# Order of the attention's matmuls on TensorE, and where a sample's own heads are picked

## The chip, the cores and the metric

The kernel runs on one core of a Trainium2 chip. The metric is the device time of one execution in microseconds. All arithmetic is in 32-bit floats. PE is TensorE (PEld its weight loads), DVE is VectorE, ACT ScalarE, POOL GpSimd, SP the engine that issues most loads. PSUM has eight banks of 512 columns here, `ps[:, bank, :]`.

## What is computed

One inference step of a two-layer decoder, for a prompt of 1024 tokens and for 8 sample sequences of 8 new tokens each. Layer 1 holds the part in question, stick-breaking attention with 12 heads of 64 channels. Cut to this part, the reference is:

```python
def stick_breaking(q, k, v, bias, q_pos, k_pos):
    z = einsum('bqhd,bkhd->bhqk', q, k) * 64 ** -0.5 + bias
    mask = k_pos < q_pos
    log_keep = where(mask, log_sigmoid(-z), 0)
    log_after = cumsum(log_keep, axis=3, reverse=True) - log_keep
    a = where(mask, exp(log_sigmoid(z) + log_after), 0)
    return einsum('bhqk,bkhd->bqhd', a, v)

mix_p = sb_prompt(qp, kp, vp, bias)
mix_s = sb_sample(qs, ks, vs, bias, past_k[page_table], past_v[page_table])
```

The prompt attends to itself, in blocks of 128 queries. Each sample attends to 2048 past positions, kept in 16 pages of 128, and to its own 8 new ones. Cross-attention, projections, a gated convolution network and the other layer stand before and behind.

## The kernel before

Every engine runs its own program, written by hand, and waits on semaphores. Layer 1's attention is in `pe_att` (L1040), `act_att` (L1231), `dve_att` (L1334), with loads in `sp_att` (L978) and `pool_att` (L946). All of them walk the same list `SEQ_ATT`, which mixes two kinds of steps: 64 sample steps s0 to s63 (8 samples of 8 groups of two pages) and 49 prompt steps p0 to p48. A prompt unit is a pair of heads and a block t of 128 queries; t goes 3, 0, 2, 1, 7, 4, 6, 5 for each of the 6 pairs, 48 units. Unit u sees (t + 1) * 128 keys, in chunks of at most 512: two chunks for t of 4 and more, else one. A stretch of the list reads p20 s24 s25 p21 s26 p22 s27 s28 p23 s29 s30 p24 s31 p25 s32 p26 p27 s33 p28.

**A prompt unit.** `prompt_scores(u, c)` (matmul L1140) makes the scores of both heads of chunk c in banks 3 and 4, the same two for both chunks; for the second chunk it waits until the sigmoids of the first are through. ACT's `prompt_breaks` (L1276) makes the sigmoids into `bp_s`. DVE's `prompt_left` (L1396, L1398, L1400) makes stick products of the whole unit, one head after the other. One prompt step later PE's `prompt_turn(u, c, h)` (L1148) transposes the weights, up to four 128x128 blocks of one head into one bank; ACT's `prompt_turned` (L1283) copies them to `bp_at`; `prompt_use(u, c)` (L1166) multiplies them with the values into bank 7. It is put on the list `waiting`, which `flush()` empties: at the next step, where another chunk comes, or at once when a half of a head pair ends. After the last block of a head pair, `pair_turn` (L1060) transposes the next pair's queries and keys.

**A sample step m.** `scores(m)` (L1082) multiplies queries and turned keys into bank 5; ACT's `breaks` (L1249, L1251) makes two sigmoids, DVE's `left_of` (L1367, L1370) the stick products in `s_brk`. `key_turn(m + 1, c)` (L1070), three of four transposes each, turns the next keys, and ACT's `keys` (L1243) copies them to `k_t`. `turn_weights(m - 1)` (L1096) transposes the weights of the step before; ACT's `weights` (L1257) copies them to `a_t`. `use(m - 2)` (L1113) multiplies weights and values, summing in bank 6 over a sample's eight groups. ACT's program has in each sample step: two sigmoids, three copies of keys, one copy of weights, in this order.

**Banks.** Transposes and outputs (`key_turn`, `turn_weights`, `prompt_turn`, `pair_turn`, `outputs`) use banks 0 to 2 in turn, in the order that `ring_order` writes down. `slot()` waits until the copy of the job three places earlier is done, counted by `evac`.

**A sample's end.** Bank 6 then holds 96 rows (three groups of 4 heads x 8 queries) by 256 columns (4 heads x 64), of which each row needs its own head's 64. DVE's `own_heads` (L1376) multiplies bank 6 with a mask three times, into a 96x768 `s_out` that is zero but for the own heads. PE's `outputs` (L1126) gathers the heads with six matmuls against `query_of`; ACT copies the 128x48 result to `o_raw` (L1266) and rounds it into `act_hi` (L1268); DVE's L1384 makes the rest. `use` of a sample's first group waits until DVE has read bank 6 of the sample before.

**Loads.** SP's program has, per group, the value loads, which wait for `use` four groups earlier, and then the key loads two groups ahead, which wait for the third `key_turn` of their buffer's last group. POOL loads the prompt's queries, keys and values of the next head pair.

Of the kernel before, what the change touches and what calls it, by code (L numbers as in the profile page):

```python
# [26 lines left out]
P = 128  # L27
# [40 lines left out]
def build(nc, A, O, scratch):  # L68
    es = ExitStack()
    with es:  # L70
# [90 lines left out]
        s_out = r("s_out", [96, MIX])  # L161
# [878 lines left out]
        def pe_att(pe):  # L1040
# [60 lines left out]
            def use(G):  # L1101
                b, g = G // NGR, G % NGR
                pe.wait_ge(evac, RING["w", G] + 1)
                pe.wait_ge(bs_v[G % 4], 32 * (G // 4 + 1))
                if g == 0:
                    pe.wait_ge(bs_vn, 16 * (b + 1))
                if g == 0 and b:

                    pe.wait_ge(bs_o, 3 * b)
                for j in range(2):  # L1110
                    for c in range(3):
                        rows = slice(32 * c, 32 * c + 32)
                        last = pe.matmul(ps[rows, 6, 0:256], a_t[:, G % 2, j, rows], pv_ring[G % 4][:, j, c * 256:(c + 1) * 256],  # L1113
                                         start=(g == 0 and j == 0), stop=(g == NGR - 1 and j == 1), skip_group_check=True)
                if g == 0:
                    for c in range(3):
                        rows = slice(32 * c, 32 * c + 32)
                        last = pe.matmul(ps[rows, 6, 0:256], a_new[:, rows], v_new[:, c * 256:(c + 1) * 256],
                                         start=False, stop=False, skip_group_check=True)
                last.then_inc(bs_av, 1)  # L1120

            def outputs(b):
                pe.wait_ge(bs_o, 3 * b + 3)
                bank = slot("o", b)
                for a in range(NPAIR):
                    last = pe.matmul(ps[:, bank, a * NQ:(a + 1) * NQ], s_out[:, a * P:(a + 1) * P], query_of[0:96, :],  # L1126
                                     start=True, stop=True, skip_group_check=True)
                last.then_inc(bs_mt, 1)
# [61 lines left out]
            for kind, m in SEQ_ATT:  # L1190
                if kind == "s":
                    more = m + 1 < NG_S
                    scores(m)
                    if more:
                        key_turn(m + 1, 0)
                    flush()
                    if more:
                        key_turn(m + 1, 1)
                    if m >= 2:
                        use(m - 2)  # L1200
                    if more:
                        key_turn(m + 1, 2)
# [4 lines left out]
                else:  # L1207
                    if m < NBU:
                        prompt_scores(m, 0)
                    flush()  # L1210
                    if m:
# [3 lines left out]
                    if m < NBU and len(spans(BU[m][1])) > 1:  # L1215
                        prompt_scores(m, 1)
# [14 lines left out]
        def act_att(act):  # L1231
# [30 lines left out]
            def outputs(b):  # L1262
# [3 lines left out]
                act.activation(o_raw[:, :], ps[:, RING["o", b] % RT, 0:NPAIR * NQ], ACT.Copy).then_inc(evac, 1)  # L1266
# [37 lines left out]
            for kind, m in SEQ_ATT:  # L1304
# [11 lines left out]
                else:  # L1316
                    if m < NBU:
                        prompt_breaks(m, 0)
                    if m:
                        prompt_turned(m - 1, 0)  # L1320
                    if m < NBU and len(spans(BU[m][1])) > 1:
                        prompt_breaks(m, 1)
# [11 lines left out]
        def dve_att(dve):  # L1334
# [37 lines left out]
            def own_heads(b):  # L1372

                dve.wait_ge(bs_av, (b + 1) * NGR + 4)
                for c in range(3):
                    dve.tensor_tensor(s_out[:, c * 256:(c + 1) * 256].rearrange("p (h d) -> p h d", d=HD),  # L1376
                                      ps[0:96, 6, 0:256].rearrange("p (h d) -> p h d", d=HD),
                                      head12[:, 4 * c:4 * c + 4].unsqueeze(2).broadcast_to([96, 4, HD]),
                                      ALU.mult).then_inc(bs_o, 1)
# [29 lines left out]
            for kind, m in SEQ_ATT:  # L1409
                if ready:  # L1410
                    prompt_out(ready.pop())
                if kind == "s":
# [3 lines left out]
                    if m >= 9 and m % NGR == 1:  # L1416
                        own_heads(m // NGR - 1)
# [6 lines left out]
            own_heads(NB - 1)  # L1424
# [806 lines left out]
```

## Time and profile before

| | |
|---|---|
| time, three runs | 3217.12, 3222.2, 3223.3 us; median 3222.2 |
| profiled execution | 3219.72 us |
| its span, first to last instruction | 3218.2 us |
| PE, PEld busy | 3006.1 us (93%), 2676.4 us (83%) |
| DVE, ACT, POOL busy | 1724.5 us (54%), 1075.8 us (33%), 93.4 us (3%) |
| mean granted TensorE clock | 0.969 |

The span leaves out the little that lies before the first and behind the last instruction. The clock is the share of full speed that the chip granted. In a row of the timeline the first number is the start in microseconds from the span's start, the second the length from the first start to the last end of the merged instructions. Matmuls overlap in the pipeline, so the time that a group takes of TensorE is read from its start to the next group's start. A product or score of 32-bit floats is two instructions per matmul in the counts, a transpose one.

### The profile page before, as it was taken

How to read it: one execution, taken by the hardware profiler on the slowest of the kernel's cores; microseconds unless marked ns; L12 is line 12 of the kernel's file. 1: busy time of each engine (PE TensorE's matmuls, PEld its weight loads, DVE VectorE, ACT ScalarE, POOL GpSimd, SP SyncE). 2: the span in 40 equal slices, each digit the busy share in tenths (PEclk: the TensorE clock that was granted, in tenths of full speed). 3: DMA queues.
4: the chain of work that ended last, by engine and by line, in shares of the span. 5: the costliest groups of instructions: out<-in, count | busy, mean ns of one | idle time of the engine just before them, and what ended most of it. 6: DMA issues, size and time to landing. Idle time of an engine off the chain costs nothing.

```text
span 3218.2 us, 51557 instructions
## 1 busy us (share of the span) xinstructions
PE 3006.1 (93%) x20232; PEld 2676.4 (83%) x20232; DVE 1724.5 (54%) x2542; ACT 1075.8 (33%) x1793; POOL 93.4 (3%) x161
## 2 busy tenths in 40 slices
PE   6996799999999999899975989999999999999997
PEld 6995699999999999799964555555999999999996
DVE  4116324666666666730032666666236666666666
ACT  5223314222222222422243666666032222222221
POOL 0010000000000000000000000000000000000000
PEclk8998899999999999899997999999999999999998
DMA  4122211111111111222216666656301111111101
GB/s 132 53 97 79 64 40 33 40 39 39 59 39 39 39 39 58 75 87 81 94 54 222 224 207 222 217 191 209 109 27 40 44 54 39 39 39 41 57 26 67
DMA packets 190505, 269.74 MB, mean 84 GB/s; under 512 B 9672, under 2 KB 138334, under 8 KB 190396
## 3 DMA queue, kind: packets, MB, share of 16 engines
q1 hardware_dynamic: 171984, 201.68, 19.1%
q0 software_dynamic: 17632, 66.17, 6.3%
q8 instruction: 80, 1.31, 0.2%
q10 hardware_dynamic: 780, 0.34, 0.0%
q14 instruction: 29, 0.24, 0.0%
HBM read 242.70 MB, written 32.14 MB: 85 GB/s over the span
## 4 chain that ended last, share of the span: by engine, by line
PE 85%; DVE 7%; ACT 4%; DMA 2%; issue 1%; ACTq 0%; SPq 0%; POOL 0%; DVEq 0%; POOLq 0%
PE ps L329 23%; PE ps L330 23%; PE ps L331 23%; PE ps L1070 3%; PE ps L438 2%; PE ps L1140 2%; PE ps L1113 2%; PE ps L1166 2%; PE ps L1082 2%; DVE x L1947 1%; DVE left L1398 1%; ACT bp_s L1276 1%; PE ps L1148 1%; DMA pk_raw<-in_cache_sb_k_dram 1%; DVE bp_s L1400 1%
## 5 line engine op out<-in xcount | busy, mean ns | idle before, releaser
L329 PE MATMUL ps<-act_hi,w_hi 128*128 128x370 f32 x2112 | 701.5, 332 | 1.4 <-DVE act_lo L473 1.4
L1947 DVE TENSOR_TENSOR x<-x,ps 128x512 f32<-128x512 f32 (+1 forms) x792 | 538.9, 687 | 305.4 <-PE ps L331 304.5
L330 PE MATMUL ps<-act_lo,w_hi 128*128 128x370 f32 x2112 | 700.8, 332 | 0.0
L331 PE MATMUL ps<-act_hi,w_lo 128*128 128x370 f32 x2112 | 698.8, 331 | 0.0
L329 PE MATMUL ps<-w_hi,act_hi 128*128 128x256 f32 (+1 forms) x1800 | 507.3, 282 | 5.7 <-DVE w_lo L325 2.0
L330 PE MATMUL ps<-w_lo,act_hi 128*128 128x256 f32 (+1 forms) x1800 | 506.7, 282 | 0.0
L331 PE MATMUL ps<-w_hi,act_lo 128*128 128x256 f32 (+1 forms) x1800 | 505.2, 281 | 0.0
L329 PEld LDWEIGHTS ps<-act_hi,w_hi 128*128 128x128 f32 x2112 | 398.1, 188 | 5.7 <-DVE act_lo L473 1.7
L330 PEld LDWEIGHTS ps<-act_lo,w_hi 128*128 128x128 f32 x2112 | 397.9, 188 | 2.0
L331 PEld LDWEIGHTS ps<-act_hi,w_lo 128*128 128x128 f32 x2112 | 397.5, 188 | 0.0
L325 DVE TENSOR_TENSOR w_lo<-w_raw,w_hi 128x2048 fp32r<-128x2048 f32 x73 | 167.3, 2292 | 350.5 <-ACT w_hi L321 350.5
L329 PEld LDWEIGHTS ps<-w_hi,act_hi 128*128 128x128 f32 (+1 forms) x1800 | 330.7, 184 | 6.6 <-issue 2.3
L330 PEld LDWEIGHTS ps<-w_lo,act_hi 128*128 128x128 f32 (+1 forms) x1800 | 331.0, 184 | 0.0
L331 PEld LDWEIGHTS ps<-w_hi,act_lo 128*128 128x128 f32 (+1 forms) x1800 | 331.0, 184 | 0.0
L329 PE MATMUL ps<-d_hi,g_hi 128*128 128x512 f32 (+1 forms) x792 | 310.7, 392 | 17.9 <-DVE d_lo L1882 17.9
L330 PE MATMUL ps<-d_lo,g_hi 128*128 128x512 f32 (+1 forms) x792 | 310.0, 391 | 0.0
L331 PE MATMUL ps<-d_hi,g_lo 128*128 128x512 f32 (+1 forms) x792 | 309.9, 391 | 0.0
L1914 ACT ACTIVATE g_hi<-cv_u 128x1024 fp32r<-128x1024 f32 x44 | 46.6, 1060 | 610.0 <-DVE cv_u L1961 610.0
L321 ACT ACTIVATE w_hi<-w_raw 128x2048 fp32r<-128x2048 f32 x73 | 139.0, 1904 | 161.6 <-PE ps L331 145.9
L1904 ACT ACTIVATE up_g<-ps 128x1110 f32<-128x1110 f32 x44 | 48.4, 1099 | 431.0 <-PE ps L331 431.0
L329 PEld LDWEIGHTS ps<-d_hi,g_hi 128*128 128x128 f32 (+1 forms) x792 | 144.9, 183 | 50.8 <-issue 18.9
L331 PEld LDWEIGHTS ps<-d_hi,g_lo 128*128 128x128 f32 (+1 forms) x792 | 144.8, 183 | 36.6
(281 smaller groups left out, 3596.7 us busy)
## 6 DMA issues: line engine op xcount, KB each, us to landing
pk_raw<-in_cache_sb_k_dram SPq DMA_DIRECT2D x128, 384.0 KB, 3.6
w_raw<-in_w_up_dram SPq DMA_DIRECT2D x88, 512.0 KB, 4.8
d_raw<-in_w_down_dram POOLq DMA_DIRECT2D x44, 512.0 KB, 3.7
projected<-stage POOLq DMA_DIRECT2D x13, 1024.0 KB, 5.2
pv_hi<-in_cache_sb_v_dram SPq DMA_DIRECT2D x32, 384.0 KB, 4.0
pv_lo<-in_cache_sb_v_dram SPq DMA_DIRECT2D x32, 384.0 KB, 4.0
pv_raw<-in_cache_sb_v_dram SPq DMA_DIRECT2D x32, 384.0 KB, 4.3
pv_own<-in_cache_sb_v_dram SPq DMA_DIRECT2D x32, 384.0 KB, 4.1
```

The lines of the kernel that those rows point to most:

```text
L321: act.activation(w_hi[:, par], w_raw[:, :, :], ACT.Copy).then_inc(wh_ok, 1)
L325: dve.tensor_tensor(w_lo[:, par], w_raw[:, :, :], w_hi[:, par].bitcast(F32), ALU.subtract).then_inc(w_ok, 1)
L329: pe.matmul(out, ahi, bhi, start=first, stop=False, **kw)
L330: pe.matmul(out, ahi, blo, start=False, stop=False, **kw)
L331: return pe.matmul(out, alo, bhi, start=False, stop=last, **kw)
L438: last = pe.matmul(out, src(t, k), diag[0:ROWS[t], t, 0:ROWS[t]], start=True, stop=True, skip_group_check=True)
L1070: last = pe.transpose(ps[:, bank, (2 * u + j) * P:(2 * u + j + 1) * P], pk_raw[:, 2 * (G % 2) + j, a * P:(a + 1) * P], ident[:, :])
L1082: last = pe.matmul(ps[32 * j:32 * j + 32, 5, 0:2 * P], qb[:, b, 2 * j + r, :], k_t[:, 2 * j + r, :], start=(r == 0), stop=(r == 1), skip_g ...
L1113: last = pe.matmul(ps[rows, 6, 0:256], a_t[:, G % 2, j, rows], pv_ring[G % 4][:, j, c * 256:(c + 1) * 256], start=(g == 0 and j == 0), sto ...
L1140: pe.matmul(ps[:, 3 + h, 0:n], q_t[rows, t * P:(t + 1) * P], kk_t[rows, k0:k0 + n], start=True, stop=True).then_inc(bp_z, 1)
L1166: last = pe.matmul(ps[rows, 7, (t % 4) * P:(t % 4 + 1) * P], sb_v[:, i % 2, k0 + j, rows], bp_at[:, (W_BEFORE[u] + c) % 2, h, j * P:(j + 1 ...
L1947: dve.tensor_tensor(xs, xs, ps[0:ROWS[t], DN_BANK[(2 * t + c) % 4], :], ALU.add).then_inc(dn_ev, 1)
```

## The change

In a sample step the waiting prompt products and `use(m - 2)` go ahead of `scores(m)`, and the three `key_turn` follow it in one run with `turn_weights`. In a prompt step with two chunks the scores of both chunks come first, then the transposes of the unit before, and ACT's program is put in the same order (L1316 on). A sample's end is done in another way: DVE copies bank 6 as it is, 96x256, in one instruction; PE transposes it in two 96x128 halves; and ACT picks each head's own block in four copies of 64 partitions by 24 columns. The wait counts on `bs_o` follow, one per sample. The order of the ring, DVE's order and the loads stay.

```diff
@@ -158,7 +158,7 @@
         pv_own = r("pv_own", [P, 2, MIX])
         k_t = r("k_t", [P, NPAIR, 2 * P])
         qb = r("qb", [P, NB, NPAIR, 32])
-        s_out = r("s_out", [96, MIX])
+        s_out = r("s_out", [96, 256])
         s_brk = [r("s_brk0", [96, 2 * P + NQ])]
 
         r = Region(x_at)
@@ -1106,7 +1106,7 @@
                     pe.wait_ge(bs_vn, 16 * (b + 1))
                 if g == 0 and b:
 
-                    pe.wait_ge(bs_o, 3 * b)
+                    pe.wait_ge(bs_o, b)
                 for j in range(2):
                     for c in range(3):
                         rows = slice(32 * c, 32 * c + 32)
@@ -1120,11 +1120,10 @@
                 last.then_inc(bs_av, 1)
 
             def outputs(b):
-                pe.wait_ge(bs_o, 3 * b + 3)
+                pe.wait_ge(bs_o, b + 1)
                 bank = slot("o", b)
-                for a in range(NPAIR):
-                    last = pe.matmul(ps[:, bank, a * NQ:(a + 1) * NQ], s_out[:, a * P:(a + 1) * P], query_of[0:96, :],
-                                     start=True, stop=True, skip_group_check=True)
+                for e in range(2):
+                    last = pe.transpose(ps[:, bank, e * 96:(e + 1) * 96], s_out[:, e * P:(e + 1) * P], ident[0:96, 0:96])
                 last.then_inc(bs_mt, 1)
 
             def prompt_scores(u, c):
@@ -1189,17 +1188,13 @@
 
             for kind, m in SEQ_ATT:
                 if kind == "s":
-                    more = m + 1 < NG_S
-                    scores(m)
-                    if more:
-                        key_turn(m + 1, 0)
                     flush()
-                    if more:
-                        key_turn(m + 1, 1)
                     if m >= 2:
                         use(m - 2)
-                    if more:
-                        key_turn(m + 1, 2)
+                    scores(m)
+                    if m + 1 < NG_S:
+                        for c in range(3):
+                            key_turn(m + 1, c)
                     if m:
                         turn_weights(m - 1)
                     if m >= 10 and m % NGR == 2:
@@ -1208,12 +1203,12 @@
                     if m < NBU:
                         prompt_scores(m, 0)
                     flush()
+                    if m < NBU and len(spans(BU[m][1])) > 1:
+                        prompt_scores(m, 1)
                     if m:
                         for h in range(2):
                             prompt_turn(m - 1, 0, h)
                         waiting.append((m - 1, 0))
-                    if m < NBU and len(spans(BU[m][1])) > 1:
-                        prompt_scores(m, 1)
                     if m and len(spans(BU[m - 1][1])) > 1:
                         for h in range(2):
                             prompt_turn(m - 1, 1, h)
@@ -1263,7 +1258,13 @@
                 act.wait_ge(bs_mt, b + 1)
                 if b:
                     act.wait_ge(bs_lo, b)
-                act.activation(o_raw[:, :], ps[:, RING["o", b] % RT, 0:NPAIR * NQ], ACT.Copy).then_inc(evac, 1)
+                for hh in range(2):
+                    rows = slice(hh * HD, (hh + 1) * HD)
+                    src = ps[rows, RING["o", b] % RT, 0:192].rearrange("p (e c h q) -> p c e h q", e=2, c=3, q=NQ)
+                    for e in range(2):
+                        last = act.activation(o_raw[rows, :].rearrange("p (c e q) -> p c e q", e=2, q=NQ)[:, :, e],
+                                              src[:, :, e, 2 * e + hh], ACT.Copy)
+                last.then_inc(evac, 1)
                 act.wait_ge(evac, RING["o", b] + 1)
                 act.activation(act_hi[:, 0:NPAIR, SEQ + b * NQ:SEQ + (b + 1) * NQ],
                                o_raw[:, :].rearrange("p (a q) -> p a q", q=NQ), ACT.Copy).then_inc(bs_hi, 1)
@@ -1316,10 +1317,10 @@
                 else:
                     if m < NBU:
                         prompt_breaks(m, 0)
+                    if m < NBU and len(spans(BU[m][1])) > 1:
+                        prompt_breaks(m, 1)
                     if m:
                         prompt_turned(m - 1, 0)
-                    if m < NBU and len(spans(BU[m][1])) > 1:
-                        prompt_breaks(m, 1)
                     if m and len(spans(BU[m - 1][1])) > 1:
                         prompt_turned(m - 1, 1)
                     if m and half_end(m - 1):
@@ -1369,14 +1370,10 @@
                 dve.wait_ge(bs_scan, G + 1)
                 dve.tensor_tensor(s, s, s_left[:, at + 1:at + 1 + w], ALU.mult).then_inc(bs_a, 1)
 
-            def own_heads(b):
+            def heads_out(b):
 
                 dve.wait_ge(bs_av, (b + 1) * NGR + 4)
-                for c in range(3):
-                    dve.tensor_tensor(s_out[:, c * 256:(c + 1) * 256].rearrange("p (h d) -> p h d", d=HD),
-                                      ps[0:96, 6, 0:256].rearrange("p (h d) -> p h d", d=HD),
-                                      head12[:, 4 * c:4 * c + 4].unsqueeze(2).broadcast_to([96, 4, HD]),
-                                      ALU.mult).then_inc(bs_o, 1)
+                dve.tensor_copy(s_out[:, :], ps[0:96, 6, 0:256]).then_inc(bs_o, 1)
 
             def outputs(b):
                 dve.wait_ge(bs_hi, b + 1)
@@ -1414,14 +1411,14 @@
                         outputs(m // NGR - 1)
                     left_of(m)
                     if m >= 9 and m % NGR == 1:
-                        own_heads(m // NGR - 1)
+                        heads_out(m // NGR - 1)
                 else:
                     for h in range(2):
                         if m < NBU:
                             prompt_left(m, h)
                     if m and half_end(m - 1):
                         ready.append(m // 4 - 1)
-            own_heads(NB - 1)
+            heads_out(NB - 1)
             outputs(NB - 1)
             dve.wait_ge(bs_lo, NB)
 
```

## Rows read from the trace of the kernel before

**Rows 1.** Windows, whole attention stage: us, busy of PE, PEld, DVE, ACT, POOL, clock, DMA
```profile
1740.00:2260.00 520.00, 465.30 (x4343) 292.72 (x4343) 335.35 (x467) 324.75 (x727) 11.05 (x12) 0.97 0.65 224
```

**Rows 2.** Waits of the PE in the attention stage: total us, times, longest
```profile
PE ps L1096 <- DVE s_brk L1370: 14.8, 6, 2.7
PE ps L1082 <- ACT k_t L1243: 10.0, 19, 0.8
```

**Rows 3.** Timeline, PE, one block: start us, length, line, tiles, xcount, idle before
```profile
1968.56 1.13 PE L1140 MATMUL ps<-kk_t,q_t 64*128 64x512 f32 x4
1969.62 1.09 PE L1148 MATMUL ps<-ident,bp_s 128*128 128x128 f32 x8
1971.04 0.92 PE L1140 MATMUL ps<-kk_t,q_t 64*128 64x384 f32 x4 [0.33 <-ACT bp_s L1276]
1971.88 0.44 PE L1148 MATMUL ps<-ident,bp_s 128*128 128x128 f32 x2
1972.25 1.09 PE L1166 MATMUL ps<-bp_at,sb_v 128*64 128x128 f32 x16
1973.27 1.06 PE L1082 MATMUL ps<-k_t,qb 128*32 128x256 f32 x12
1974.27 0.66 PE L1070 MATMUL ps<-ident,pk_raw 128*128 128x128 f32 x4
1974.85 0.44 PE L1166 MATMUL ps<-bp_at,sb_v 128*64 128x128 f32 x4
1975.22 0.66 PE L1070 MATMUL ps<-ident,pk_raw 128*128 128x128 f32 x4
...
1978.15 1.06 PE L1082 MATMUL ps<-k_t,qb 128*32 128x256 f32 x12 [0.52 <-ACT k_t L1243]
...
1981.65 0.34 PE L1096 MATMUL ps<-ident,s_brk 96*128 96x96 f32 x2
1981.93 1.13 PE L1140 MATMUL ps<-kk_t,q_t 64*128 64x512 f32 x4
```

**Rows 4.** Timeline, ACT, the same block
```profile
1969.72 1.27 ACT L1276 ACTIVATE bp_s<-ps,bias 128x512 f32<-128x512 f32 x2 [0.57 <-PE ps L1140]
1970.87 1.08 ACT L1283 ACTIVATE bp_at<-ps 128x512 f32<-128x512 f32 x2
1971.98 1.05 ACT L1276 ACTIVATE bp_s<-ps,bias 128x384 f32<-128x384 f32 x2
...
1974.39 0.47 ACT L1249 ACTIVATE s_brk<-ps,bias 96x256 f32<-96x256 f32 x1 [1.02 <-PE ps L1082]
...
1975.12 0.59 ACT L1243 ACTIVATE k_t<-ps 128x512 f32<-128x512 f32 x1
...
1977.99 0.32 ACT L1257 ACTIVATE a_t<-ps 128x192 f32<-128x192 f32 x1
```

**Rows 5.** Groups of instructions that handle the sample heads, attention stage
```profile
L1126 PE MATMUL ps<-query_of,s_out 96*128 96x8 f32 x96 | 12.0, 257 | 1.2 <-DVE s_out L1376 1.2
...
L1376 DVE TENSOR_TENSOR s_out<-ps,head 96x256 f32<-96x256 f32 x24 | 8.6, 410 | 2.7 <-PE ps L1113 2.7
...
L1266 ACT ACTIVATE o_raw<-ps 128x48 f32<-128x48 f32 x8 | 1.7, 211 | 8.7 <-PE ps L1126 8.7
```

**Rows 6.** Timeline, PE: where the sample weights waited longest for the Vector engine
```profile
1956.57 0.38 PE L1096 MATMUL ps<-ident,s_brk 96*128 96x96 f32 x2 [2.74 <-DVE s_brk L1370]
```

**Rows 7.** Timeline, PE: a short prompt unit, from its step to the next
```profile
2006.56 0.49 PE L1140 MATMUL ps<-kk_t,q_t 64*128 64x128 f32 x4
...
2013.05 0.92 PE L1140 MATMUL ps<-kk_t,q_t 64*128 64x384 f32 x4
```

**Rows 8.** Timeline, PE: a sample product that waited for the heads, and the next prompt step
```profile
1897.79 1.93 PE L1113 MATMUL ps<-pv_hi,a_t 128*32 128x256 f32 x12 [2.35 <-DVE s_out L1376]
...
1902.71 1.13 PE L1140 MATMUL ps<-kk_t,q_t 64*128 64x512 f32 x4
```

**Rows 9.** Windows, around one fall of the granted clock
```profile
1890.00:1902.00 12.00, 9.22 (x80) 5.53 (x78) 8.48 (x12) 4.87 (x13) 0.00 (x0) 0.86 0.39 136
```

## The prediction

> **What bounds the kernel now.** I read the windows first: the attention stage is 520 us of the span, with TensorE busy for 465, its weight loads for 293, Vector for 335 and Scalar for 325, at a mean clock of 0.97 [rows 1]. Everything the diff touches lies there. TensorE looks full, so I read the waits next: what it waits for is Vector's `s_brk` (14.8 us) and Scalar's copies of the keys (10.0) [rows 2]. Then I read one block of the timeline (prompt unit 22, sample steps 27 and 28) on TensorE and Scalar [rows 3, 4]. I write S, T, U for a prompt chunk's scores, transposes and products; V, Z, K, W, O for a sample step's products, scores, key turns, weight turn and outputs; p for a prompt step and s for a sample step.
>
> Two things are to be seen. First, each change of kind costs time: U of 16 matmuls takes 1.02 us to the next start, U of 4 takes 0.37 [rows 3]. That is 0.054 each, and about 0.15 fixed. Four key transposes take 0.58 and eight transposes under one fixed part would take 1.02. Second, the order written by hand covers latency. S1 starts 2.48 us after S0, because both chunks use the same two banks and S1 waits until both sigmoids of S0 have ended (1969.72 + 1.27); T0 fills 1.06 to 2.08 of that, and 0.33 stays idle [rows 3, 4]. After a Z, U and V likewise run while Scalar makes two sigmoids and copies the keys.
>
> **What goes, part by part.** Fewer changes of kind: writing out both orders over the 64 sample and 49 prompt steps and counting them gives 496 before and 287 after (V and Z have one shape and count as one kind). 209 x 0.15 = 31 us less on TensorE. O goes from 12 instructions, 12.0/8 = 1.5 us [rows 5], to two transposes of W's shape, 0.34 [rows 3]: 1.1 less, eight times. Vector's three products of 0.41 become one copy of 0.41 [rows 5]. Scalar's one copy of 0.21 becomes four of a quarter of the columns on half the partitions. No row shows one. Bounds are 0.21 [rows 5] and 0.32, the wider W copy [rows 4], each; I take 0.21, as the smaller shape is nearer, so +0.6. Scalar then ends 0.6 later, and the next S0's sigmoids stand behind it. So an O is worth -0.5 for seven of them. The last O ends the stage in a chain with nothing beside it: Vector -0.7, TensorE -1.1, Scalar +0.6, so -1.2. O together: **-4.7**.
>
> No DMA issue is moved in SP's or POOL's program. Key loads wait for the third K, value loads for a V four steps back; both counts move by a microsecond or two within a step and the loads run two to four steps ahead, so I cost this at nothing. Without that cover a late key load would stand in front of K, W and all behind it.
>
> **What comes: latencies without cover.** I walk the block of rows 3 and 4 in the new order, 0 being 1968.56, with the durations shown.
> - S0 at 0, S1 at 2.48 as before, since it waits for the same sigmoids; nothing stands between (U was flushed one step earlier), so the idle time is 1.4.
> - T0 and T1 in one run from 3.32, but Scalar now has S1's sigmoids first (3.42 to 4.47) and copies T0 from 4.36; the pair takes 1.08 and ends at 5.44. The fourth transpose group waits for a bank until 5.0, and U0 for the pair: it starts at 5.5 in place of 3.69.
> - U0 and U1 run together to 6.8. V takes 0.89 (Z's 1.00 without the change of kind behind it) and Z starts at 7.7 (before: 4.71), with U1 and V already done.
> - From Z's start Scalar's sigmoids begin at +1.12 and the first key copy at +1.85, ending at +2.44. K's twelve transposes are over at +2.3; W, the next user of the three-bank ring, needs that copy, so it starts at +2.5.
> - The new wait: V of s28 stands first in its step and needs the copy of the W just made, which Scalar does behind three key copies (two copies of 0.6 take 1.08, so one each 0.5): +1.85 + 1.5 + 0.32 = +3.7. Behind V in TensorE's queue stand Z28, all its keys and W. So V at 11.4, Z28 at 12.3, its W at 14.8, next block at 15.0. Before: 13.37 (1981.93). **+1.7**.
>
> The same for every group of eight prompt units, six groups. The two-chunk units with 7, 6, 5 and 4 as block numbers t:
> - t = 6 is the block above, t = 5 has its form: 1.7 each, bounds 0.5 (S1's sigmoids shorter, more cover) and 2.5. 6 x 3.4 = +20.4.
> - t = 4: S1 has only 128 columns and its sigmoids leave earlier, between 0 and 1.7; I take 0.7: +4.2.
> - t = 7: U0 is late by the same mechanism, but there W waited 2.74 us for Vector [rows 6], which first works through two heads of 1024 columns, begun by S1's sigmoids. S1 does not move, so Vector hides the delay: 0. If Vector were quicker it would cost 2 us each, +12 in all.
> - One-chunk units keep their order, but the following s now begins with U, directly behind the T whose copies it needs; before, Z and K0 stood between. For t = 0 [rows 7]: T ends at 1.45, U waits for two copies until 2.6, takes 1.02, V 0.89, Z at 4.5, W at 7.27, next step at 7.5 against 6.49: +1.0. The other such place is smaller (fewer copies to wait for), 0 to 0.7, taken as 0.3. +1.3 in five groups: +6.5.
> - s18 waited 2.35 us for the three products on Vector [rows 8]. One copy ends 0.66 sooner, V at 1897.1, then Z at 1898.4, W 2.5 later, O: next step at 1901.4 instead of 1902.71. That is -1.3 where the sums above have +1.7 - 0.5: -2.5.
>
> Sum: 20.4 + 4.2 + 6.5 - 2.5 - 4.7 = **+23.9 us**. The walk holds the 31 us saved, as it uses runs with one fixed part; so the new waits come to about 55. On the profiled execution's 3219.7 us (span 3218.2, 1.5 around it) that gives 3243.6; the median of the runs shown, 3222.2, is 2.5 above it, so I forecast 3246.
>
> The Trainium skill says (Trainium Kernel Development and Optimization, Best Practices) that tiling makes TensorE's computing faster but not the evacuation of PSUM. By TensorE's own sum the time would be 3222 - 31 - 9 = 3182; by evacuation, the walk. The trace shows the second where U0 and V stand behind Scalar's copies.
>
> **Rivals.**
> - *Faster, the changes of kind decide.* If Scalar keeps ahead, the 31 and 9 us come free: 3182; half of the new waits would give 3246 - 27 = 3219. For: TensorE is the fullest engine [rows 1], and every saved change is real. Against: 0.33 and 0.52 of idle time already stand at S1 and Z with the cover in place [rows 3]. It decides if the new waits come to less than 36 us instead of 55. The rule of the Trainium skill that a change of tiling mode drains TensorE (TensorEngine Tiling (Array Packing), Tiling Modes, Key Properties) gives this result; the 0.15 us per change in the rows agrees with it.
> - *No change, Vector hides it.* What I gave to t = 7 alone could hold for t = 6 and 5, if Vector were last there too: then t = 4, the small units, s18 without the block's 1.7 (-0.8) and O are left, 3222.2 + 4.2 + 6.5 - 0.8 - 4.7 = 3227. For: Vector is 65% busy [rows 1]. Against: W of the block's second sample step (1981.65) shows no wait for Vector [rows 3].
> - *Slower still, the clock.* More holes in TensorE could let the granted clock fall more often. One fall from 2.4 towards 1.2 GHz, where TensorE had stood for 2.35 us [rows 8], left a mean of 0.86 over 12 us and cost (1 - 0.86) x 12 = 1.7 us [rows 9]. Two more per group: 12 x 1.7 = +20, 3266. For: the stage's 55 us without TensorE [rows 1] would nearly double. Against: no new hole is over 2 us, and the long holes (2.74, 2.35) shrink.
>
> **How the numbers follow.** A measurement of this kernel can tell about 0.2%, 6.4 us. The forecast has a chance of 0.62; the clock 0.10; no change 0.11; faster 0.17. The forecast's own range is 3231 to 3260: the bounds of t = 6 and 5 alone are -14 and +10, and Scalar's four copies at the upper bound add 8 x 0.4 = 3. A range for 8 in 10 reaches down to a case where half of the new waits stays hidden and up to the clock: 3211 to 3268; it leaves out most of the faster case. Faster 0.16, same 0.11, slower 0.73.
>
> **What would show it.** Right: S0 to S1 still 2.48 us with the hole grown to 1.4; U0 of t = 6 at about 5.5 us after S0; V in the second of two sample steps waiting for Scalar's `a_t` copy, some 24 times by about 1 us; key transposes in runs of 12 taking 1.36; O at 0.3; the W waits at t = 7 falling below 2 us. Wrong: TensorE's idle time in the stage growing by under 36 us, or V finding its weights already copied.

## The result, and the profile after

| | before | after |
|---|---|---|
| median of seven runs | 3217.12 us (3207.99 to 3223.3) | 3231.18 us (3228.02 to 3242.05) |
| profiled execution | 3219.72 us | 3237.73 us |
| attention stage in that profile | 515.8 us | 539.3 us |

The ratio is 1.0047, with a 95% interval of 1.0033 to 1.0060: the kernel became 11 to 19 us slower. The forecast was 24 us slower (3246 against 3222.2), in a range of 3211 to 3268. A second comparison further down, with seven more runs, gave 1.0053 (1.0035 to 1.0071). The stage runs here from the first scores of s0 to the last rounding of a sample's output.

The busy time of TensorE on the page of the changed kernel (93% and 83% before):

```profile
PE 2985.2 (92%) x20152; PEld 2670.0 (83%) x20152; DVE 1721.2 (53%) x2526; ACT 1069.6 (33%) x1817; POOL 93.0 (3%) x161
```

The windows of the whole stage, before and then after; the columns are those of rows 1.

```profile
1745.00:2261.50 516.50, 462.96 (x4332) 290.69 (x4332) 335.56 (x468) 323.69 (x727) 11.05 (x12) 0.97 0.65 222
```

```profile
1743.00:2282.50 539.50, 447.08 (x4252) 290.90 (x4252) 332.90 (x452) 317.17 (x750) 10.56 (x12) 0.96 0.61 211
```

TensorE is busy 15.9 us less (462.96 to 447.08), and the stage is 23.5 us longer: TensorE stands for 92 us instead of 54. So work was saved and more was lost in waiting. The waits of TensorE in the changed kernel say where (columns as in rows 2; L1139 is S, L1165 U, L1113 V, L1147 T, L1096 W):

```profile
PE ps L1139 <- ACT bp_s L1277: 30.7, 25, 1.4
PE ps L1165 <- ACT bp_at L1284: 14.7, 16, 1.3
PE ps L1113 <- ACT a_t L1252: 14.4, 22, 0.8
...
PE ps L1147 <- ACT bp_at L1284: 7.5, 15, 0.7
PE ps L1096 <- DVE s_brk L1371: 4.3, 6, 0.9
PE ps L1113 <- DVE s_out L1376: 2.7, 1, 2.7
```

S for the sigmoids has 30.7 us in 25 places, V for ScalarE's copy of its weights 14.4 in 22, U for its copies 14.7. None of these three was above 8.3 before; the two waits of rows 2 are gone (Z for the keys) or shrunk (W for VectorE, 14.8 to 4.3).

The block of prompt unit 22 and sample steps 27 and 28 on TensorE, which answers to rows 3:

```profile
1975.13 0.35 PE L1096 MATMUL ps<-ident,s_brk 96*128 96x96 f32 x2
1975.61 0.36 PE L1126 MATMUL ps<-ident,s_out 96*128 96x96 f32 x2
1975.90 1.13 PE L1139 MATMUL ps<-kk_t,q_t 64*128 64x512 f32 x4
1978.38 0.92 PE L1139 MATMUL ps<-kk_t,q_t 64*128 64x384 f32 x4 [1.35 <-ACT bp_s L1277]
1979.22 1.20 PE L1147 MATMUL ps<-ident,bp_s 128*128 128x128 f32 x9
1981.01 0.30 PE L1147 MATMUL ps<-ident,bp_s 128*128 128x128 f32 x1 [0.58 <-ACT bp_at L1284]
1981.40 1.31 PE L1165 MATMUL ps<-bp_at,sb_v 128*64 128x128 f32 x20
1982.65 1.06 PE L1113 MATMUL ps<-pv_lo,a_t 128*32 128x256 f32 x12
1983.54 1.04 PE L1082 MATMUL ps<-k_t,qb 128*32 128x256 f32 x12
1984.51 1.53 PE L1070 MATMUL ps<-ident,pk_raw 128*128 128x128 f32 x12
1986.10 0.35 PE L1096 MATMUL ps<-ident,s_brk 96*128 96x96 f32 x2
1987.19 1.06 PE L1113 MATMUL ps<-pv_raw,a_t 128*32 128x256 f32 x12 [0.74 <-ACT a_t L1252]
1988.08 1.04 PE L1082 MATMUL ps<-k_t,qb 128*32 128x256 f32 x12
...
1990.92 0.70 PE L1139 MATMUL ps<-kk_t,q_t 64*128 64x512 f32 x2
```

and on ScalarE, which answers to rows 4:

```profile
1976.04 0.54 ACT L1265 ACTIVATE o_raw<-ps 64x24 f32<-64x24 f32 x4
1976.61 0.24 ACT L1269 ACTIVATE act_hi<-o_raw 128x48 fp32r<-128x48 f32 x1
1977.06 1.27 ACT L1277 ACTIVATE bp_s<-ps,bias 128x512 f32<-128x512 f32 x2 [0.20 <-PE ps L1139]
1979.32 1.05 ACT L1277 ACTIVATE bp_s<-ps,bias 128x384 f32<-128x384 f32 x2 [1.00 <-PE ps L1139]
1980.27 1.42 ACT L1284 ACTIVATE bp_at<-ps 128x512 f32<-128x512 f32 x4
...
1985.36 1.56 ACT L1238 ACTIVATE k_t<-ps 128x512 f32<-128x512 f32 x3
1986.79 0.34 ACT L1252 ACTIVATE a_t<-ps 128x192 f32<-128x192 f32 x1
```

Measured from S0, 1975.90: S1 at 2.48 with a hole of 1.35; the last transposes of T1 wait 0.58 for a bank, because ScalarE makes S1's sigmoids (1979.32) before T0's copies (1980.27); U0 at 5.50, Z at 7.64, V of the second step at 11.29, held back until ScalarE's `a_t` copy at 1986.79 is done, and the next block at 15.02. The walk had 2.48, 5.5, 7.7, 11.4 and 15.0. The block took 13.37 before. One more wait is in these rows without a mark, since the view marks no idle time under 0.15 us: K in a run of 12 takes 1.59 to the start of W (1984.51 to 1986.10), where it takes 1.43 when W finds its bank free, as in e4. That comes in nearly every sample step.

### The profile page after: what moved, and what is told of

It reads as the page before. It is cut to its first block, busy times and chain, and to the rows that moved or that the text cites. A ratio compares the mean times of both kernels' runs of the same rounds, so it can differ in the third digit from the quotient of the medians.

```text
span 3236.1 us, 51405 instructions
## 1 busy us (share of the span) xinstructions
PE 2985.2 (92%) x20152; PEld 2670.0 (83%) x20152; DVE 1721.2 (53%) x2526; ACT 1069.6 (33%) x1817; POOL 93.0 (3%) x161
## 4 chain that ended last, share of the span: by engine, by line
PE 83%; DVE 7%; ACT 6%; DMA 2%; issue 1%; ACTq 0%; SPq 0%; POOL 0%; DVEq 0%; POOLq 0%
PE ps L329 23%; PE ps L330 23%; PE ps L331 23%; PE ps L438 2%; PE ps L1139 2%; ACT bp_s L1277 2%; PE ps L1113 2%; PE ps L1165 2%; PE ps L1070 1%; DVE x L1944 1%; PE ps L1082 1%; DVE left L1395 1%; PE ps L1147 1%; DMA pk_raw<-in_cache_sb_k_dram 1%; ACT k_t L1238 1%
```

## The experiments

Most blocks repeat to 0.02 us between profiles, so this table compares them: the time from S0 of a unit to S0 of the next (all sample steps between them included), less the same block before. An entry is from the units named, which stand for their kind in the six groups; blocks with an output, or in which the granted clock fell (they are off by up to 3 us), are left out.

| block | before | after | e1 | e2 | e4 | e5 | e6 | e9 |
|---|---|---|---|---|---|---|---|---|
| t = 7 and two s (unit 20) | 15.40 | 0.00 | +0.06 | 0.00 | 0.00 | 0.00 | 0.00 | 0.00 |
| t = 4 and one s (5) | 9.89 | +0.64 | -0.18 | +0.98 | +0.48 | -0.34 | -0.24 | -1.36 |
| t = 6 and two s (22, 30) | 13.37 | +1.66 | +0.15 | +1.81 | +1.15 | -0.1 | +1.43 | +0.6 |
| t = 5 and two s (15, 23) | 15.95 | +1.22 | 0.00 | +1.21 | +0.70 | -0.52 | +0.40 | -1.32 |
| t = 3 and one s (16) | 8.68 | -0.03 | -0.03 | 0.00 | -0.19 | -0.19 | +0.21 | +0.06 |
| t = 0 and one s (25) | 6.49 | +0.76 | +0.76 | 0.00 | +0.64 | -0.32 | -1.20 | -1.34 |
| t = 2 and one s (18) | 6.62 | +0.30 | +0.30 | 0.00 | +0.17 | -0.32 | -0.58 | -0.70 |
| t = 1 and one s (19) | 6.16 | +0.77 | +0.77 | 0.00 | +0.61 | -0.34 | -0.62 | -0.77 |

The theory, L: the change saves TensorE's changes of kind, and loses more where S1, U and V now stand directly behind what ScalarE has to do for them. The rivals: K, the changes of kind decide and the loss comes from another part (the heads, the copies); C, more holes make the granted clock fall more often; and VectorE hiding more than the walk gave it.

**e1: the sample step alone.** From the kernel before, with the order of prompt step and heads left as they were:

```diff
-                    scores(m)
-                    if more:
-                        key_turn(m + 1, 0)
                     flush()
-                    if more:
-                        key_turn(m + 1, 1)
                     if m >= 2:
                         use(m - 2)
-                    if more:
-                        key_turn(m + 1, 2)
+                    scores(m)
+                    if m + 1 < NG_S:
+                        for c in range(3):
+                            key_turn(m + 1, c)
```

> Only the sample step has the new order; prompt steps and heads are as before. Theory L (uncovered latency, mostly in the prompt step): the 163 changes of kind that go (24 us) are eaten by U directly behind its T and V directly behind its W; walking the blocks with the rows of before gives about 0 for t = 6, -0.3 for t = 5, -0.2 for t = 4, +1.0 for the small units, so +3 us in all, between -5 and +8. Theory K (the changes of kind decide, and the loss of the whole change has another source): -24 us. Theory C (the granted clock): no hole over 1.2 us, so no more falls, -10 to -24.

Measured: 3234.3 us against 3219.59, ratio 1.0038 (1.0024 to 1.0053), 8 to 17 us slower. K's -24 is out; so is C's. L had the direction and was too low. The blocks came within 0.3 us of the walk for t = 6 (+0.15), 5 (0.00) and 4 (-0.18). The small units cost 0.76 to 1.07 per group, and a wait not in the walk stood beside them. The waits of TensorE in e1:

```profile
PE ps L1113 <- ACT a_t L1253: 13.9, 20, 0.8
...
PE ps L1166 <- ACT bp_at L1279: 6.9, 10, 1.1
PE ps L1113 <- DVE s_out L1372: 6.2, 2, 4.9
```

V waits 13.9 us for its weights' copy and U 6.9 for its own, as L says. The third line is V of a sample's first group, which waits until VectorE has read the last sample's heads (4.9 us the longest). With V at the head of its step, that wait holds Z and K as well, and with the three products on VectorE it lasts longer.

**e2: the prompt step alone.** `prompt_scores(m, 1)` ahead of the transposes and, on ScalarE, `prompt_breaks(m, 1)` ahead of `prompt_turned(m - 1, 0)`; sample step and heads as before.

```diff
                     flush()
+                    if m < NBU and len(spans(BU[m][1])) > 1:
+                        prompt_scores(m, 1)
                     if m:
...
-                    if m < NBU and len(spans(BU[m][1])) > 1:
-                        prompt_scores(m, 1)
```

> Only the prompt step has the new order, on TensorE and ScalarE; sample steps and heads are as before. Theory L: S0 to S1 stays 2.48 us with a hole of 1.4, U0 of a two-chunk unit starts about 1.8 us (t = 6), 1.5 (t = 5) and 0.9 (t = 4) later, t = 7 is hidden behind VectorE: 6 x 4.2 = +25 us, between +15 and +28. Theory K: 39 changes of kind less, -6 us. Theory C: as L or more, with more falls of the clock than the five after the stage's start in the changed kernel's profile.

Measured: 3231.34 us, ratio 1.0043 (1.0026 to 1.0060), 8 to 19 us slower, under the 25 but far from K's -6. Two waits of TensorE in e2 (L1140 is S here, L1096 W):

```profile
PE ps L1140 <- ACT bp_s L1276: 30.7, 25, 1.4
...
PE ps L1096 <- DVE s_brk L1370: 3.5, 5, 0.8
```

S waits for the sigmoids as long as in the changed kernel, 30.7 us in 25 places: that wait is the prompt step's alone. W's wait for VectorE falls from 14.8 to 3.5: at t = 7 the later U hides in it, and the block stays at 15.40. The blocks give 6 x (0.98 + 1.81 + 1.21) = 24 us, the stage in this run's profile is 18 us longer (533.8), and the times say 8 to 19; the gap is taken up at the end of the next section.

**e3: the heads alone.** Both orders as before; the parts of the change in VectorE's heads, in `outputs` on PE and on ACT, and in the waits for `bs_o`. Its core:

```diff
-                for c in range(3):
-                    dve.tensor_tensor(s_out[:, c * 256:(c + 1) * 256].rearrange("p (h d) -> p h d", d=HD),
...
+                dve.tensor_copy(s_out[:, :], ps[0:96, 6, 0:256]).then_inc(bs_o, 1)
...
-                for a in range(NPAIR):
-                    last = pe.matmul(ps[:, bank, a * NQ:(a + 1) * NQ], s_out[:, a * P:(a + 1) * P], query_of[0:96, :],
...
+                for e in range(2):
+                    last = pe.transpose(ps[:, bank, e * 96:(e + 1) * 96], s_out[:, e * P:(e + 1) * P], ident[0:96, 0:96])
```

> Only the handling of a sample's heads is new; both orders are as before. Outputs take 0.3 us of TensorE in place of 1.5; ScalarE's four copies took 0.53 us together in the changed kernel's profile, against 0.21. So -0.8 us for seven outputs and -1.5 for the last: -7 us, between -10 and -3. A theory that the four copies or the two transposes are what costs the change its time would have +5 us or more.

Measured: 3214.16 us, ratio 0.9985 (0.9973 to 0.9996), 1 to 9 us faster. A block with an output loses 1.1 us (unit 33: 8.08 to 6.98; units 7 and 39 the same; unit 46 loses 0.7). The parts add up: 12.2 + 13.8 - 4.8 = 21 us by the ratios, against 15 for the whole, within the intervals.

**e4: V behind Z.** The changed kernel with one line moved, and as many changes of kind:

```diff
                     flush()
-                    if m >= 2:
-                        use(m - 2)
                     scores(m)
+                    if m >= 2:
+                        use(m - 2)
```

> The changed kernel with V behind Z in the sample step (U, Z, V, K, K, K, W): as many changes of kind, 287, but V no longer stands first behind the W whose copy it needs, and the key copies start earlier against K. Theory L: V's 14 us of waits for ScalarE go, Z waits for the last key copy instead (0.4 us sooner), and W's wait for the first key copy goes (0.2 us in some 60 steps): 12 to 18 us faster than the changed kernel, so within 6 us of the kernel before. Theory K: as the changed kernel, +14 us, since no change of kind goes.

Measured: 3220.62 us, ratio 1.0004 (0.9992 to 1.0016): 1 us from the kernel before, 14 from the changed one. K said no difference. Three waits of TensorE in e4 (lines as in the changed kernel, L1082 is Z):

```profile
PE ps L1139 <- ACT bp_s L1277: 30.7, 25, 1.4
...
PE ps L1082 <- ACT k_t L1238: 10.1, 19, 0.8
...
PE ps L1113 <- ACT a_t L1252: 0.8, 2, 0.4
```

V's 14.4 us are 0.8, and Z waits 10.1 for the last key copy, as in the kernel before [rows 2]. S's 30.7 us are untouched. So the two listed waits together lose only 3.5 us; the larger part is W's wait for its bank, which the list leaves out. With V between Z and K the key copies keep ahead, and K in a run of 12 takes 1.43 to W's start (1974.02 to 1975.45 in e4) instead of 1.59: about 9 us over 61 steps.

**Both kernels once more.** The same two kernels again, for the question why the stage grew by 23.5 us in the profiles and the medians by 14.

> The kernel before once more, for a second profile. In the first pair of profiles the attention stage (first sample scores to the last rounding of a sample's output) took 515.8 us before and 539.3 after, 23.5 more, while the medians of the runs differ by 14. Theory N (noise): the stage moves by some us from run to run with falls of the clock and late loads; here 512 to 522 us, with the blocks that show neither repeating to 0.1 us. A theory that the stage is fixed to 1 us and the rest of the program became faster by 9 us: 515 to 517 us, and the rest 9 us longer than in all other kernels.

> The changed kernel once more, for a second profile and time. Theory N: stage between 526 and 540 us, with the blocks of t = 6 again 1.7 and those of t = 5 again 1.2 us longer than before, t = 7 unchanged; time 10 to 19 us above the kernel before. The fixed-stage theory: 538 to 540 us.

Measured: before, 3216.07 us, stage 518.7; after, 3236.62 us (ratio 1.0053), stage 538.7. The stage thus grew by 20 to 23.5 us in the profiles. The stage before was 2.9 us longer than in the first profile, outside the 515 to 517 of the fixed-stage theory. The time outside the stage differed by 6.5 us between the two profiles of one kernel (2702.4 and 2695.8 before), so a pair of profiles cannot tell 14 from 20. The granted clock accounts for that difference: summed over the clock records of the traces, 83 us of clock were not granted outside the stage in the first profile and 76 in the second. With the table's values alone the whole change comes to: six groups at 0.64 + 1.66 + 1.22 - 0.03 = 20.9, small units 5.4 (without unit 27, in whose block the clock fell), six outputs at the -0.81 of unit 33 (0.68 to 0.79 in three others; the seventh stands in a t = 7 block, which did not change) -4.9, and the stage's end -2.0 (from the last V to the last rounding 3.07 us instead of 5.02): **+19 us**, at the upper end of the first interval and inside the second.

**e5: grouped by kind, but with scores first.** The heads as changed, the prompt step as before, and a sample step that has three runs (Z and V; U; K and W) and keeps the covers. The step as it stands in e5:

```diff
                     scores(m)
                     if m >= 2:
                         use(m - 2)
                     flush()
                     if m + 1 < NG_S:
                         for c in range(3):
                             key_turn(m + 1, c)
```

> Heads as changed, prompt step as before, and in the sample step Z, V, U, then K, K, K, W: grouped by kind (339 changes of kind in place of 496), but with scores first, so that the sigmoids and copies run beside V and U, V a whole Z behind the copy of its weights, and U behind Z and V instead of directly behind its T. Theory L: the saving comes out where cover is left; walking the block of t = 6 gives 12.7 us against 13.4, t = 5 about 0.7 less, t = 4 0.4 less, t = 3 0.2 less, small units 0.8 less, t = 7 none, so 17 us, and 5 more for the heads: 22 us faster than the kernel before, between 14 and 28. Theory that grouping costs in itself (longer runs of transposes, or the clock): no faster than the heads alone, -5 us.

Measured: 3203.76 us against 3221.63, ratio 0.9946 (0.9927 to 0.9965), 11 to 24 us **faster than the kernel before**. The blocks of t = 5, 4 and 3 and the small units came within 0.2 us of the walk. The block of t = 6 did not (no more than 0.2 shorter where 0.7 was walked): the timeline of TensorE in e5, S0 and the second sample step.

```profile
1966.38 1.13 PE L1139 MATMUL ps<-kk_t,q_t 64*128 64x512 f32 x4
...
1975.65 1.06 PE L1082 MATMUL ps<-k_t,qb 128*32 128x256 f32 x12 [0.53 <-ACT k_t L1238]
...
1979.43 0.38 PE L1096 MATMUL ps<-ident,s_brk 96*128 96x96 f32 x2 [0.40 <-DVE s_brk L1371]
1979.75 1.13 PE L1139 MATMUL ps<-kk_t,q_t 64*128 64x512 f32 x4
```

W of the second sample step waits 0.40 for VectorE, and the block ends at 13.37 as before. What TensorE saved there, the wait for VectorE took: the rival "VectorE hides it" in the place where it holds.

**e6: U in the hole.** The changed kernel with `flush()` taken out of the sample step, so that U waits until the next prompt step and runs between S0 and S1.

```diff
                 if kind == "s":
-                    flush()
                     if m >= 2:
                         use(m - 2)
```

> The changed kernel without the emptying of the list of waiting U in the sample step: U is done in the next prompt step, behind S0, where the two-chunk units have their hole of 1.4 us, and no longer stands directly behind its T. 316 changes of kind in place of 287. Theory L: the hole takes U in at no cost, and U's waits for its copies (14.7 us in the changed kernel) mostly go: the block of t = 4 gets 0.9 us shorter than in the changed kernel, t = 6 0.2, the small units 1.0 to 1.3, t = 7 unchanged; about 3.5 per group, 20 us less than the changed kernel, so 0 to 8 us faster than the kernel before. Theory K: 29 more changes of kind, 4 us slower than the changed kernel.

Measured: 3212.59 us against 3221.45, ratio 0.9972 (0.9957 to 0.9988): 9 us faster than the kernel before, 24 less than the changed one by the ratios, with 29 changes of kind more. In the list of waits the hole at S1 goes from 30.7 to 19.2 us and U's wait for its copies from 14.7 to 7.8. How much of the 9 us is the clock stands with the medians below.

**e7: ScalarE's old order.** The changed kernel with T0's copies ahead of S1's sigmoids on ScalarE.

```diff
-                    if m < NBU and len(spans(BU[m][1])) > 1:
-                        prompt_breaks(m, 1)
                     if m:
                         prompt_turned(m - 1, 0)
+                    if m < NBU and len(spans(BU[m][1])) > 1:
+                        prompt_breaks(m, 1)
```

> The changed kernel with ScalarE's old order in the prompt step: T0's copies ahead of S1's sigmoids. Theory L: in the block of t = 6 U0 starts at about 5.1 us after S0 instead of 5.5, since T0's copies no longer stand behind S1's sigmoids; but S1's sigmoids, which start VectorE, come 1.2 us later, and the blocks of t = 7, where VectorE is last, grow by about 1.2 us over the 15.1 and 15.4 that they took before and after. If VectorE did not hide the t = 7 blocks, they would not grow.

Measured: 3249.36 us in a single execution, so the blocks are compared here and not the times. The changed kernel's t = 7 block, unit 20 and steps 24 and 25, S0 and W on TensorE, and the start of VectorE's work in it:

```profile
1946.19 1.13 PE L1139 MATMUL ps<-kk_t,q_t 64*128 64x512 f32 x4
...
1961.20 0.38 PE L1096 MATMUL ps<-ident,s_brk 96*128 96x96 f32 x2 [0.87 <-DVE s_brk L1371]
```

```profile
1950.55 0.69 DVE L1393 TENSOR_SCALAR left<-bp_s 128x1024 f32<-128x1024 f32 x1 [4.04 <-ACT bp_s L1277]
```

The same in e7, with the S0 and U0 of unit 22 behind it:

```profile
1947.58 1.13 PE L1139 MATMUL ps<-kk_t,q_t 64*128 64x512 f32 x4
...
1963.50 0.38 PE L1096 MATMUL ps<-ident,s_brk 96*128 96x96 f32 x2 [2.57 <-DVE s_brk L1371]
...
1963.90 1.25 PE L1139 MATMUL ps<-kk_t,q_t 64*128 64x512 f32 x4
...
1977.72 1.13 PE L1139 MATMUL ps<-kk_t,q_t 64*128 64x512 f32 x4
...
1982.88 1.09 PE L1165 MATMUL ps<-bp_at,sb_v 128*64 128x128 f32 x16
```

```profile
1952.86 0.69 DVE L1393 TENSOR_SCALAR left<-bp_s 128x1024 f32<-128x1024 f32 x1 [4.95 <-ACT bp_s L1277]
```

VectorE starts 5.28 us after S0 in place of 4.36; W, which waits for it, comes at 15.92 in place of 15.01, and the block takes 16.32 in place of 15.40: 0.92 more, where about 1.2 was expected. So VectorE does set the end of these blocks, and the later U costs nothing there. U0 of unit 22 starts at 5.16 instead of 5.50, as expected, but its block gets no shorter: U1 then waits for T1's copies, which stand behind S1's sigmoids on ScalarE.

**e9: both.** The order Z, V, K, K, K, W of e5, with U moved to the next prompt step as in e6; prompt step as before. Against e5:

```diff
                     scores(m)
                     if m >= 2:
                         use(m - 2)
-                    flush()
                     if m + 1 < NG_S:
```

> The mixed order (Z, V, K, K, K, W; prompt step as before; heads as changed) with U done in the next prompt step behind S0. There U fills what was left of the wait of S1 for S0's sigmoids (0.33 us), but T0 is then too much for it, so that S1 and with it VectorE start up to 0.6 us later in two-chunk units. Theory L: blocks of t = 4 1.0 us shorter than in the mixed order, t = 6 0.25, others about even: 5 us less than the mixed order, 20 to 28 us faster than the kernel before; if the later S1 reaches VectorE's chain at t = 7, those blocks grow and it is even with the mixed order.

Measured: 3198.21 us against 3221.45, ratio 0.9919 (0.9894 to 0.9945), 18 to 34 us faster than the kernel before and the best here. In its list of waits S hardly waits any more (0.6 us), and W for VectorE, 19.7 us, is now the largest. One expectation failed: the block of t = 6 was to be 0.25 shorter than in e5, and is 0.6 longer. With U and T0 ahead of it S1 starts 3.11 after S0 there instead of 2.48, VectorE starts that much later, and it was VectorE that already ended this block in e5.

## Why the prediction was right, and where not

**Direction and mechanism: right.** The block that the prediction walked came out at 15.02 us against 15.0, with every start within 0.12 us. e1, e2 and e4 to e7 each moved one of its causes and moved the blocks with it. The rule of the Trainium skill that I set beside it (Trainium Kernel Development and Optimization, Best Practices) is that tiling makes TensorE's computing faster, but not the evacuation of PSUM. The change tiles nothing anew, but the trace agrees in kind: TensorE's busy time fell by 15.9 us, U and V waited for the copies out of PSUM, and the stage grew by 23.5.

**The changes of kind: real, but priced too high.** The 0.15 us is the fixed part of a run of U. Where rows with and without a change stand side by side, a change is worth less: V takes 0.89 to the next start in front of Z (1982.65 to 1983.54), and V or Z before took 1.00 in front of K. At that 0.11, 209 changes are an estimated 23 us and not 31. The rule of the Trainium skill that a change of tiling mode drains TensorE (TensorEngine Tiling (Array Packing), Tiling Modes, Key Properties) agrees with the 0.11. Neither the 31 nor the 55 us of new waits was measured as such: busy time fell by 15.9 us, outputs included, where 31 and 9 were counted, and idle time grew by 39, a little over the 36 below which the prediction was to be wrong. The forecast did not suffer, since the walk goes by starts of rows and needs neither total. Two slips in the working are without effect too: twelve key transposes in a run were given 1.36, where the rows of 4 and of 8 give 1.46 and e4 shows 1.43; and the 55 us had the outputs' 4.7 already taken off, the 36 beside it had not, so 60 stands against 36.

**t = 6: right** (1.7 forecast, 1.66 measured). **t = 7: right** (0; shown by e7). **t = 4: right** (0.7; 0.64), with some luck, as 0.7 was a choice between bounds of 0 and 1.7.

**t = 5: too high.** I took the 1.7 of t = 6 for it; it cost 1.22, so 2.9 us too much over six groups. S1 is shorter there and its sigmoids let T0's copies start sooner, 3.95 after S0 (unit 23) instead of 4.37 (unit 22), which the bounds named.

**Small units: close** (6.5 forecast, 5.4 measured without unit 27).

**O: wrong term.** The step "Scalar then ends 0.6 later, and the next S0's sigmoids stand behind it" failed. The group of ScalarE's copies in the changed kernel, which answers to the last of rows 5:

```profile
L1265 ACT ACTIVATE o_raw<-ps 64x24 f32<-64x24 f32 x32 | 4.2, 184 | 2.2 <-PE ps L1126 2.1
```

One copy is 0.18, but four in a row take 0.54 together (1976.04), and the rounding behind them ends at 1976.85, before the sigmoids of the next S0 can start (1977.06, 1.16 after S0 as without an output). So ScalarE took nothing back: e3 shows the whole 1.1 us of TensorE in three of four blocks. In the changed kernel 0.3 of it goes elsewhere: O starts 0.48 after W (1975.13, 1975.61), where two transposes take 0.17, for it needs a bank whose keys ScalarE is still copying. An output is worth 0.7 to 0.8 instead of 0.5, the last one 2.0 instead of 1.2: -6.9 in all, not -4.7.

**s18: wrong, by the clock.** V came 13.37 us after S0 of unit 14, against 13.34 forecast; the next block should have followed 4.3 us later:

```profile
1898.85 1.93 PE L1113 MATMUL ps<-pv_hi,a_t 128*32 128x256 f32 x12 [2.73 <-DVE s_out L1376]
1900.53 1.10 PE L1118 MATMUL ps<-v_new,a_new 128*32 128x256 f32 x6
1901.38 1.42 PE L1082 MATMUL ps<-k_t,qb 128*32 128x256 f32 x12
1902.73 1.53 PE L1070 MATMUL ps<-ident,pk_raw 128*128 128x128 f32 x12
...
1905.08 1.13 PE L1139 MATMUL ps<-kk_t,q_t 64*128 64x512 f32 x4
```

It followed 6.2 later. V takes 1.68 and Z 1.35 to the next start, where they take 0.89 and 0.97 at full clock: TensorE had stood for 2.73 us and ran at the lower level behind it: the granted clock is 0.50 from 1898.85 to 1901.00, which is 1.2 GHz. The forecast took that time at full clock. So the -2.5 was nothing.

Together: 23.9 - 2.9 - 1.1 - 2.2 + 2.5 = 20.2, and 0.8 less for small differences at t = 3, 4 and 6: the 19 us of the blocks, against 14 and 17 in the medians of the runs. The miss of s18 made up for part of the others, which is luck.

**The rivals.** *Faster, the changes of kind decide*: not so here, since the waits came to more than the savings; but it is what e5 and e9 are, and its point of decision, how far ScalarE keeps ahead, was the right one. *VectorE hides it*: true at t = 7, and in e5 at t = 6; not in the changed kernel at t = 6 and 5. *The clock*: not the cause. Of the 47 blocks six or seven hold a fall in the two profiles before, and six in those after; the granted clock of the profiled run is 0.970 in the changed kernel, 0.969 and 0.970 before, and 0.966 in e9, the fastest of all. Over all executions the clock went the other way, as the next paragraph shows.

**The medians and the clock.** The medians lie below the sums of blocks (14 and 17 against 19 here, 14 against 24 in e2). Most of the gap is the mean granted clock, which is known for each execution: the kernel before ran from 3229 us at 0.965 to 3210 at 0.972, so 0.001 of clock goes with nearly 3 us. Its median over the 56 executions run beside the experiments is 0.969; over the 14 of the changed kernel it is 0.971, in e2 0.972. Executions at 0.970 alone, compared with each other:

| kernel | executions at 0.970 | us |
|---|---|---|
| before | 9 | 3212.5 to 3217.8, median 3216.1 |
| changed | 3 | 3236.4 to 3237.7 |
| e1 | 1 | 3226.9 |
| e2 | 1 | 3239.7 |
| e3 | 1 | 3212.8 |
| e4 | 2 | 3226.4 and 3226.9 |
| e5 | 1 | 3201.6 |
| e6 | 2 | 3214.6 and 3215.2 |
| e7 | 1 | 3249.4 |
| e9 | 1 | 3192.5 |

At one clock the whole change costs about 20 us and e2 about 24, as their blocks say. e4 stands 10 us above the kernel before and 10 below the changed one, and e6 is level with the kernel before: the nearness of the one and the 9 us of the other in the medians are the clock's. The order of the kernels stays. **Not settled** is why the clock is higher with the new prompt step (medians 0.971 to 0.972 in the changed kernel, e2, e4 and e6; 0.966 to 0.969 in the kernel before, e1, e3, e5 and e9). Idle time alone is not the reason: TensorE stands for 71 us of the stage in e1 and for 70 in e6.

## What to carry to other kernels

An order that looks ragged may be there to cover latency: before gathering like instructions, name for each one what it waits for and what runs meanwhile. Gather those whose inputs are ready anyway (key transposes here), start first what begins the longest chain on other engines (Z), and put what consumes a fresh copy (U, V) behind something else. Then a grouping nearly as strong (340 changes of kind for 287), with the new heads, gains 26 us where the change lost 14 by its medians.

## What was not expected of the hardware

Four small copies on ScalarE, 0.18 us long each, took 0.54 together, 0.12 from start to start; a single one of 128x48 had taken 0.21 [rows 5]. Splitting a small copy costs less than its length times the count.

Falls of the granted clock repeat. The changed kernel's two profiles show the same fall in the same block (unit 21, just after it starts), 0.66 of full speed in the mean over 10 us; the first window is of the one, the second of the other.

```profile
1962.00:1972.00 10.00, 8.65 (x68) 6.92 (x67) 6.22 (x8) 4.43 (x10) 0.00 (x0) 0.66 0.39 149
```

```profile
1960.40:1970.40 10.00, 8.65 (x65) 6.83 (x64) 6.32 (x8) 4.54 (x10) 0.00 (x0) 0.66 0.43 158
```

TensorE had stood there for 0.87 us and then for 1.35 in a hole that the change made. The block took 2.7 us more than before in both, where the t = 4 block of group 0 (unit 5) took 0.64 more.

A median of a few executions can hide part of a change in the granted clock. Here the loss at one clock was 20 us and the first medians showed 14, because the slower kernel was granted more of the clock.
